# The opening of an eight-core encoder kernel: weights loaded in smaller pieces, and other warming transposes

## The diff under test

Unit 0 is loaded in four pieces and unit 1 in two, each piece contiguous in memory and with a signal of its own; the host stores these two units piece by piece. Before, unit 0 came in two halves of its columns, and unit 1 whole. The 26 transposes of the identity ahead of the rows' transposes are gone, and 5 instead of 20 stand behind them. On ScalarE the squares of the own rows are taken in one go before the rows' first half is rounded, and unit 2 is rounded ahead of the bias. On VectorE the halo is scaled first, and the low part of the rows' second half comes after the four pieces of unit 0. TensorE takes the product with the low part of the first tile of each pair behind both tiles' products with the high part.

```diff
-WARM_START = 26
-WARM_ROWS = 20
+WARM_START = 0
+WARM_ROWS = 5
...
-    first_loaded = sem("first_loaded")
+    first_loaded = [sem(f"first_loaded{e}") for e in range(len(EARLY))]
...
-            def load_first():
-                for e, landed in enumerate((first_loaded, loaded[0])):
-                    c = slice(e * UNIT // 2, (e + 1) * UNIT // 2)
-                    sp.dma_start(raw[0][:, c], weights[0, :, c]).then_inc(landed, 16)
+            def load_piece(u, p):
+                n = PIECES[u]
+                landed = loaded[u] if p == n - 1 else first_loaded[EARLY.index((u, p))]
+                rows_of = weights[u, p * P // n:(p + 1) * P // n, :].rearrange("r (a c) -> (r a) c", a=n)
+                sp.dma_start(raw[u][:, piece(u, p)], rows_of).then_inc(landed, 16)
...
-            load_first()
-            for i in range(1, UNITS):
+            for u, n in PIECES.items():
+                for p in range(n):
+                    load_piece(u, p)
+            for i in range(len(PIECES), UNITS):
...
                         own_pass(XS, 1, WH, 0, [own[p]], BANK)
-                        if p % 2 == 0:
-                            pe.wait_ge(*piece_of(0, p, w_lo, piece_lo))
-                            own_pass(XS, 0, WL, 0, [own[p]], BANK)
+                    pe.wait_ge(*piece_of(0, 2 * h, w_lo, piece_lo))
+                    own_pass(XS, 0, WL, 0, [own[2 * h]], BANK)
                     x_there(0, "h")
...
             def hi_piece(u, p):
-                act.wait_ge(first_loaded if (u, p) in ((0, 0), (0, 1)) else loaded[u], 16)
+                act.wait_ge(loaded[u] if p == PIECES[u] - 1 else first_loaded[EARLY.index((u, p))], 16)
...
-            square_h(0, "o", [0])
+            square_h(0, "o")
             xt_hi(0, "o", 0)
-            square_h(0, "o", [1])
             hi_piece(0, 0)
...
             square_h(0, "h")
+            hi(2)
             round_bias()
-            hi(2)
...
+            scale_xt_halo(0)
             xt_lo(0, "o", 0)
-            scale_xt_halo(0)
             lo_piece(0, 0)
             xt_lo(0, "h", 0)
             lo_piece(0, 1)
-            xt_lo(0, "o", 1)
             lo_piece(0, 2)
             lo_piece(0, 3)
+            xt_lo(0, "o", 1)
             lo_piece(1, 0)
             lo_piece(1, 1)
+            lo(2)
             split_bias()
-            lo(2)
...
+    for u, n in PIECES.items():
+        weights[u] = weights[u].reshape(P, n, UNIT // n).transpose(1, 0, 2).reshape(P, UNIT)
```

## The program it belongs to

```python
def rms_norm(x, g):
    xf = x.astype(jnp.float32)
    y = xf * lax.rsqrt(jnp.mean(xf * xf, axis=-1, keepdims=True) + EPS)
    return (y * g.astype(jnp.float32)).astype(x.dtype)

def gmlp_mixer(hn, w_in, b_in, ln_g, ln_b, w_s, b_s, w_out):
    bsz, seq, _ = hn.shape
    z = jax.nn.gelu(hn @ w_in + b_in)      # the change acts on the start of this product
    u, v = jnp.split(z, 2, axis=-1)
    v = layer_norm(v, ln_g, ln_b)
...
    gated = u * mixed.reshape(bsz, seq, GMLP_HALF)
    return gated @ w_out

def reference(x, ...):
    h = x                                  # 1024 rows of 1024
    for layer in range(DEPTH):             # two layers
...
        hn = rms_norm(h, norm_mix_pre[layer])
        mix = gmlp_mixer(...) if layer < N_A_LAYERS else swa_sink_mixer(...)
        h = h + rms_norm(mix, norm_mix_post[layer])
        ff = swiglu(rms_norm(h, norm_ffn_pre[layer]), f_w_gate_up[layer], f_w_down[layer])
        h = h + rms_norm(ff, norm_ffn_post[layer])
    return h
```

## The kernel as it stood

| | us |
|---|---|
| median of 3 runs (448.46 to 449.36) | 449.14 |
| the profiled execution | 448.77 |
| its span, slowest core (others from 445.3) | 447.0 |
| TensorE products busy | 436.5 (98%) |
| VectorE busy | 339.7 (76%) |
| ScalarE busy | 281.2 (63%) |

### Its profile

One profiled execution on the slowest core, in us unless ns is written; L12 is line 12 of the kernel. 1 busy time (PEld: TensorE's weight loads), 2 busy tenths in 40 slices (PEclk: granted clock), 3 DMA queues, 4 the chain that ended last, 5 costly groups with the idle time before them and its releaser, 6 DMA issues.

```text
span 447.0 us, 5380 instructions; the slowest of 8 cores (445.3 to 447.0 us)
## 1 busy us (share of the span) xinstructions
PE 436.5 (98%) x2054; PEld 350.6 (78%) x2054; DVE 339.7 (76%) x368; ACT 281.2 (63%) x339; POOL 31.2 (7%) x53
## 2 busy tenths in 40 slices
PE   8899999999999999999999999999999999999994
PEld 7688887777887787888888888877767788888883
DVE  2859689998646969666767645379887999999882
ACT  3788655554346787566565553385866987778751
POOL 3202020000010600000000000040000100000000
PEclk9999999999999999999999999999999999999998
DMA  8999979865642499866655656620899899999941
GB/s 198 340 345 335 327 267 266 298 224 191 207 180 94 158 290 301 287 235 229 241 188 196 239 226 244 225 95 0 248 309 350 308 309 329 348 338 345 345 160 47
DMA packets 16957, 110.19 MB, mean 247 GB/s; under 512 B 2506, under 2 KB 2506, under 8 KB 4388
## 3 DMA queue, kind: packets, MB, share of 16 engines
q1 hardware_dynamic: 16740, 109.78, 72.2%
q10 hardware_dynamic: 192, 0.07, 0.1%
HBM read 109.32 MB, written 0.52 MB: 246 GB/s over the span
## 4 chain that ended last, share of the span: by engine, by line
PE 85%; DVE 6%; DMA 4%; ACT 3%; issue 1%; POOL 0%; SPq 0%; DVEq 0%; POOLq 0%; ACTq 0%
PE ps L586 55%; PE ps L593 22%; DMA raw<-weights 4%; DVE WL L1333 2%; PE ps L740 2%; DVE XS L1350 1%; PE ps L742 1%; PE ps L718 1%; PE ps L755 1%; ACT WH L1035 1%; PE ps L887 1%; PE ps L752 1%; ACT prob L1287 1%; ACT XS L1087 1%; PE ps L955 0%
## 5 line engine op out<-in xcount | busy, mean ns | idle before, releaser
L1333 DVE TENSOR_TENSOR WL<-raw,WH 128x2048 fp32r<-128x2048 f32 x94 | 214.1, 2288 | 50.5 <-ACT WH L1035 49.7
L1035 ACT ACTIVATE WH<-raw 128x2048 fp32r<-128x2048 f32 x96 | 183.4, 1915 | 58.9 <-PE ps L586 53.0
L586 PE MATMUL ps<-WH,XS 128*128 128x512 f32 x480 | 121.1, 393 | 0.6 <-ACT WH L1128 0.5
L586 PEld LDWEIGHTS ps<-WH,XS 128*128 128x128 f32 x480 | 89.1, 188 | 19.9 <-ACT WH L1128 0.7
L586 PE MATMUL ps<-WL,XS 128*128 128x512 f32 x240 | 65.3, 391 | 1.1 <-DVE WL L1414 1.1
L586 PE MATMUL ps<-WH,HS 128*128 128x512 f32 x240 | 59.5, 390 | 0.0
L586 PEld LDWEIGHTS ps<-WL,XS 128*128 128x128 f32 x240 | 45.0, 188 | 11.6 <-DVE WL L1414 2.2
L586 PEld LDWEIGHTS ps<-WH,HS 128*128 128x128 f32 x240 | 44.9, 188 | 9.3
L593 PE MATMUL ps<-WH,XS 128*128 128x512 f32 x152 | 42.7, 400 | 0.1
L593 PE MATMUL ps<-WL,XS 128*128 128x512 f32 x152 | 41.4, 392 | 0.1
L593 PEld LDWEIGHTS ps<-WL,XS 128*128 128x128 f32 x152 | 28.3, 188 | 7.1 <-DVE WL L1333 1.4
(11 more groups left out here) (173 smaller groups left out, 423.3 us busy)
## 6 DMA issues: line engine op xcount, KB each, us to landing
raw<-weights SPq DMA_DIRECT2D x98, 1024.0 KB, 10.0
ln<-ln_gb SPq DMA_DIRECT2D x4, 512.0 KB, 15.6
g_post<-gains SPq DMA_DIRECT2D x4, 512.0 KB, 8.6
raw<-weights SPq DMA_DIRECT2D x2, 512.0 KB, 9.4
h_own<-x_own SPq DMA_DIRECT2D x1, 512.0 KB, 5.1
y<-xn_own SPq DMA_DIRECT2D x2, 256.0 KB, 2.1
h_halo<-x_halo SPq DMA_DIRECT2D x1, 256.0 KB, 6.9
ws<-ws_first SPq DMA_DIRECT2D x1, 256.0 KB, 20.8
```

Source lines behind the costliest of these rows:

```text
L586: mm = nc.tensor.matmul(dst, own_part(x, k, part), w[split(u) % NW][:, slot * width:(slot + 1) * width], start=k == first, stop=k == last)
L1035: nc.scalar.activation(WH[split(i) % NW][:, :], raw[r][:, :], ACT.Copy).then_inc(w_hi, 1)
L1333: nc.vector.tensor_tensor(WL[split(i) % NW][:, :], raw[RAW[i][0]][:, :], f(WH[split(i) % NW][:, :]), ALU.subtract).then_inc(w_lo, 1)
```

## On the chip

Change in run time: -0.31%.

The changed kernel takes 0.9969 of the time of the kernel before, 95% interval 0.9956 to 0.9982: 447.7 us (447.6 to 447.9) against 449.0 us, faster by 1.3 to 1.4 us. Eight of the eleven runs of the changed kernel, and none of the eleven of the kernel before, took 467 to 469 us (so that the median of all eleven is 467.5 us), because some cores, always in pairs, had a mean granted clock near 0.93 (0.81 for some 160 us from 18 to 20 us on, in the profiles that show it); such runs are left out of every time here, and the three profiles that have such cores (the 26 transposes, the order and the halo's scaling put back) are read for the opening alone.

The account below looks back on a forecast made before the run. The prediction took TensorE to bound the kernel from 16.46 us on, with loads and splitting setting the chain before. A gain of 2.2 us less 0.3 gave 1.9 us, so 447.2 us, between 445.4 and 450.0.

Parts of the forecast that it names:

- TensorE is the bound, and what is cut ahead of it reaches the end: From 16.46 us on, TensorE runs products without a hole that matters; nearly every microsecond cut earlier reaches the end.
- A first quarter near 9.6 us, 1.3 us before the half: Unit 0's loads: a 256 KB quarter lands near 9.6 us, where the 512 KB half landed at 10.88, about 1.3 us earlier.
- The low part of the rows' second half moves off the path: On VectorE this part (1.13 us, plus the 0.77 us wait ahead of it) moves behind unit 0's four pieces.
- Unit 0's products take 5.5 us from 10.2, so unit 1's first product stands at 16.2, 2.2 us earlier: TensorE's opening: 20 products take about 5.5 us from 10.2; unit 1 starts near 16.2 instead of 18.4, 2.2 us earlier.
- 0.3 us for the slow pace at the start: Start without the 26 transposes: rows' transposes and probably first products run slow, taking 0.3 us off the gain.
- The rival, TensorE at the slow pace until about 25 us, 455 us: Some 60 early products cost 0.17 us more each, 10 us, partly hidden by waits; kernel 455 us; chance of slower 0.14.

## Afterwards

### Why the prediction was right in direction and 0.5 us too high in its gain

The main cause of the measured 1.4 us (447.7 us against 449.0, 0.9969 of the time): unit 1 of the weights is done 1.33 us earlier, while the rest of the kernel took 423.8 us in both. The mark for it is the first transpose of the factor rows, at 20.94 us instead of 22.27 on the mean of the eight cores. Unit 1 is done earlier because the third low piece of unit 0 no longer stands behind VectorE's low part of the rows' second half. Before, on every core, that piece let TensorE go on only at 15.2 to 16.5 us (16.46 on the slowest); after, on no core is that part in the chain, and TensorE goes on by itself from 13.6 us on the slowest.

In the kernel before, the order alone (one line on VectorE) gave 0.9969 of the time and the loads in pieces alone 0.9972. The order takes this wait away. The loads alone leave it in the chain of all eight cores and only let it end earlier, at 15.81 us on the slowest core. Inside the change the loads carry more: with the order put back the kernel took 0.9976, with the loads put back 1.0006.

- **TensorE is the bound, and what is cut ahead of it reaches the end.** Right: the span less the mark is 423.8 us before and after, on each core within 423.4 to 424.3.
- **A first quarter near 9.6 us, 1.3 us before the half.** Right in its mechanism and a little too cautious: the quarter landed at 9.0 on the slowest core and at 8.7 on the mean of the cores, the half before at 10.9 and 10.1. ScalarE rounded the quarter from 9.72 on the slowest core, as it was busy with the rows' high part until then, and from 9.0 on the mean, against 10.1.
- **The low part of the rows' second half moves off the path.** Right. Not seen was that order and loads are not worth their sum: alone they give 1.4 and 1.3 us, together with the warming changed 1.4.
- **Unit 0's products take 5.5 us from 10.2, so unit 1's first product stands at 16.2, 2.2 us earlier.** This term was mis-sized. As written, 10.2 and 5.5 add up to 15.7; the 16.2 holds 0.5 us that the sum does not name. The mean first product came at 10.4, but on the slowest core at 11.48 and unit 1's at 17.28, 1.1 us earlier than before instead of 2.2. What was missed is that the new chain doesn't start at the weights. On seven of the eight cores it starts at the landing of the core's rows (5.0 to 7.5 us, by core; on two cores the halo's rows, at 8.75) and runs through the slow transposes, 3.0 us for sixteen. Behind them it is TensorE itself on five cores: five warming transposes, 1.26 us, and five first products, 2.1 to 2.5 us. On two cores, the slowest one among them, it is 2.9 us of VectorE, with the scaling of the halo now ahead of the low part of the rows. With the halo's scaling put back behind, the stretch from the rows' landing to the halo's first product fell from 6.4 to 6.0 us on the mean of the cores.
- **0.3 us for the slow pace at the start.** Probably mis-sized in the same direction: with the 26 transposes put back the kernel took 0.9956 instead of 0.9969, 0.6 us, though the two intervals overlap. The sixteen transposes take 3.00 us at the slow pace; eight of them take 1.09 us instead of 1.94 at the fast one.
- **The rival, TensorE at the slow pace until about 25 us, 455 us.** It did not come: in the changed kernel no product on any core is slow after 14.5 us. It is a real mechanism all the same. With the loads put back, four of the eight cores have products 0.43 us apart until 15 to 18 us, in one case behind an idle stretch of 2.2 us, and unit 1 is done 1.2 us later on the mean than in the changed kernel; the gain is gone with it (1.0006 of the time).

The pace is read from the products: about 0.43 us from one to the next ahead of the rise and 0.227 behind it. The 1.00 that the profile's rows print for the clock ahead of the rise is no reading: on every core of the changed kernel the trace's first record of the clock stands at the rise itself (12.8 us on the slowest core of the changed kernel). Where the clock fell again, the rows show it: with the 26 transposes put back, one core had a granted clock of 0.50 from 11.5 to 14.9 us, with products about 0.43 us apart. For the two levels the Trainium skill, TensorE: Matmul & The Clock Gate, Part 1: The HAM clock gate, gives 426.7 ns for 512 columns at 1.2 GHz and 215.7 ns at 2.4 GHz; the trace agrees with the first, and its 0.227 us lies 5% above the second. The same section says that the half rate is the default and that activity releases it. The trace agrees with that too: with 26 transposes ahead, the rows' transposes were already fast.

Left open: how much the halo's scaling behind the low part would give at the end, since only its opening could be read; how the loss with the loads put back divides between the short warming and the new orders of VectorE and ScalarE, which no run changed apart from each other on those loads; and what sets the landing of the rows between 4.7 and 7.7 us on the different cores.

### What to carry to other kernels

Gains measured one at a time may not add, because once the first wait is gone another chain is next: look in the timeline for what that chain would be, and price it, on the core that is last in it. Put the engine's own pace into that chain too; here five warming transposes of 1.26 us and five slow products stood in it on five of eight cores. A warm-up has a price on either side. Without the 26 transposes ahead of the rows the kernel was probably 0.6 us slower, although they do no work; but with the loads in pieces alone they stood in the chain of five cores, and with them put back into the changed kernel one core lost the fast pace in spite of them. A mark in the timeline of each core (here, the factor rows' transposes) tells more than the span, since all that follows was the same within 1 us.

### What the runs showed of the hardware

- The same load of 512 KB, the first of each core and issued at 0.73 us, was there between 4.7 and 7.7 us, on other cores in each run. The Trainium skill, DMA: Bandwidth & Descriptors, Anatomy of one DMA, fits about 2.0 us and the bytes over 436 GB/s to a DMA of GpSimd's path, which would be an estimate of 3.2 us. This one, on SyncE, with seven other cores opening at the same time, took 3.9 to 6.9; the measurement decides.
- How long TensorE stays at the slow pace is not told by the idle stretch ahead of its products. With the loads put back, a hole of 2.2 us was followed by slow products until 16.4 us, one of 1.0 us on another core by slow products until 18.2 us, and one of 1.6 us on a third by fast ones from 11.4 us; there the clock had risen at 9.0 us, ahead of the hole.
- The granted clock in the profile's rows is 1.00 for as long as the trace has no record of it. Ahead of the first record only the distance between products tells the pace; behind it a fall shows, as the 0.50 from 11.5 to 14.9 us on one core.
